# Values of the gated recurrence projected for two heads at once and ahead of their steps, in an eight-core Trainium2 kernel

## The diff under test

The values leave `front`. A new `vproj(pr, t)` projects them for the two heads of a pair and one tile, with x^T as the stationary operand and 256 columns of weights moving, where there were 128. It writes them as bf16 into a tensor in DRAM, and `back` loads the values of its head and tile from there, but for head 0, whose values are copied straight into its tile. A table places the 32 units: pair 0 before the first step and in steps 0 to 6, pair 1 in steps 8 to 15, pairs 2 and 3 in every second step from 16 and from 32; after step 46 no value is projected. The ring of weight tiles goes from 10 to 8, with one tile of double width for the pair's value weights, and the tiles for values from 2 to 3. In the scheduler's model a transfer queues only behind those of its own issuing engine, where all queued behind one another.

```diff
@@ -95,7 +95,7 @@
         ready_t = [0.0] * n
         finish = [0.0] * n
         eng_free = {e: 0.0 for e in self.ENGS}
-        dma_free = 0.0
+        dma_free = {}
         cur_tbl = None
         ready = {e: [] for e in self.ENGS}
         for i in body:
@@ -135,8 +135,8 @@
             if op["dsem"] is not None and op["nbytes"] == 0:
                 finish[i] = t_e + dur + op["lat"]
             elif op["dsem"] is not None:
-                dma_free = max(dma_free, t_e + dur) + op["nbytes"] / DMA_RATE
-                finish[i] = dma_free + op["lat"]
+                dma_free[e] = max(dma_free.get(e, 0.0), t_e + dur) + op["nbytes"] / DMA_RATE
+                finish[i] = dma_free[e] + op["lat"]
             else:
                 finish[i] = t_e + dur + op["lat"]
             order.append(i)
@@ -284,7 +284,8 @@
 
     x_d = din("x", [SEQ, D])
     xt_d = din("xt", [NST, 128, 8 * TS])
-    w1_d = din("w1", [NH, 6, 128, 1024])
+    w1_d = din("w1", [NH, 5, 128, 1024])
+    wv_d = din("wv", [NH // 2, 128, 2048])
     tp_d = din("tp", [8, 4, 128, 2048])
     wm_d = din("wm", [8, 128, 4 * 1024])
     wo_d = din("w_out", [D, D])
@@ -295,6 +296,7 @@
     cst_d = din("cst", [128, NCST])
     out_d = nc.dram_tensor("out", [SEQ, D], F32, kind="ExternalOutput").ap()
     yD = nc.dram_tensor("yD", [8, 128, SEQ], F32, kind="Internal").ap()
+    vD = nc.dram_tensor("vD", [NH, NST, 128, 512], BF16, kind="Internal").ap()
     onD = nc.dram_tensor("onD", [128, NH, SEQ], BF16, kind="Internal").ap()
     mxD = nc.dram_tensor("mxD", [NST, 128, 8, TS], BF16, kind="Internal").ap()
     wmD = nc.dram_tensor("wmD", [8, 128, 4096], BF16, kind="Internal").ap()
@@ -346,8 +348,9 @@
 
         xT = tile("xT", 7 * K, [NST, 8, TS], BF16)
         b = Bump(71 * K, top)
-        NW = 10
+        NW = 8
         Wr = [b(f"W{i}", [8, 128], BF16) for i in range(NW)]
+        Wv = b("Wv", [8, 256], BF16)
         Tp = [b(f"Tp{i}", [8, 2, 128], BF16) for i in range(4)]
         U2 = b("U2", [32, 129], BF16)
         Y2 = b("Y2", [32, 128], F32)
@@ -359,7 +362,8 @@
         Kb = [b(f"Kb{p}", [4, 192], BF16) for p in range(2)]
         K2 = [b(f"Kc{p}", [4, 128], BF16) for p in range(2)]
         og = [b(f"og{p}", [TS], BF16) for p in range(2)]
-        vt = [b(f"vt{p}", [4, 128], BF16) for p in range(2)]
+        vt = [b(f"vt{p}", [4, 128], BF16) for p in range(3)]
+        vst = [b(f"vst{p}", [2, 2, 128], BF16) for p in range(2)]
         Kt = [b(f"Kt{p}", [4, 128], BF16) for p in range(2)]
         Tb = [b(f"Tb{p}", [4, 128], BF16) for p in range(2)]
         Eb = [b(f"Eb{p}", [4], F32) for p in range(2)]
@@ -551,6 +555,9 @@
 
         Wh = {}
 
+        def vwload(pr):
+            load(Wv.all(), wv_d[pr].rearrange("p (k n) -> p k n", k=8), "wv", 128 * 8192, cast=True)
+
         def xload(t, pieces):
             n = 8 // pieces
             for i in range(pieces):
@@ -563,9 +570,11 @@
         load(pp.all(), pp_d, "c1", 128 * NPP * 4)
         load(cst.all(), cst_d, "c0", 128 * NCST * 4)
         xload(0, 4)
-        wq0, wo0, wi0 = [wload(0, q) for q in (0, 2, 3)]
-        Wh[("h", 0)] = [wq0, wf0, wo0, wi0]
-        Wh[("g", 0)] = [wload(0, q) for q in (5, 4)][::-1]
+        wq0 = wload(0, 0)
+        vwload(0)
+        wo0 = wload(0, 2)
+        Wh[("h", 0)] = [wq0, wf0, wo0]
+        Wh[("g", 0)] = [wload(0, q) for q in (4, 3)][::-1]
         for t in range(1, NST):
             xload(t, 1)
         row["on"] = False
@@ -641,15 +650,6 @@
                     P.add("dve", lambda e, o=o, m=m, i2=i2: e.tensor_tensor_scan(
                         out=o, data0=m, data1=i2, initial=1.0, op0=ALU.max, op1=ALU.mult),
                         ks(scanmask, F2.all()), F1.all().k, dur=1.3)
-            ps = newps()
-            for tl in range(4):
-                for kc in range(8):
-                    mm(pv(ps, tl * 128, tl * 128 + 128), xT[t, kc, tl * 128:tl * 128 + 128], wi[kc, :],
-                       kc == 0, kc == 7)
-                if tl % 2 == 1:
-                    yield
-            cp(vt[p].all(), pv3(ps, 4))
-            relps(ps)
             act(F2.all(), F1.all(), AF.Ln)
             yield
             f2v = V(F1.h[:].rearrange("p (b q) -> p b q", b=4), F1.all().k)
@@ -669,9 +669,38 @@
             tt(K2[p].all(), kv[:, 64:192], e2.bc(2, [128, 4, 128]), ALU.mult, eng="pool")
             yield
 
+        def vproj(pr, t):
+            if t == 0 and pr:
+                vwload(pr)
+            for hf in range(2):
+                ps = newps()
+                for i in range(2):
+                    tl = hf * 2 + i
+                    for kc in range(8):
+                        mm(pv(ps, i * 256, i * 256 + 256), xT[t, kc, tl * 128:tl * 128 + 128], Wv[kc, :],
+                           kc == 0, kc == 7)
+                    yield
+                vs, i = ring(vst, "vst")
+                pw = psb[ps][:].rearrange("p (a h n) -> p h a n", a=2, h=2)
+                h0 = 2 * pr if pr else 1
+                if not pr:
+                    cp(vt[t % 3][2 * hf:2 * hf + 2, :], V(pw[:, 0], [("ps", ps)]))
+                n = 2 * pr + 2 - h0
+                cp(vs[2 - n:2, :, :], V(pw[:, 2 - n:2], [("ps", ps)]))
+                relps(ps)
+                dst = vD[h0:h0 + n, t].rearrange("h p n -> p h n")[:, :, hf * 256:hf * 256 + 256]
+                src = vs[2 - n:2, :, :]
+                dma("sp", dst, src.ap.rearrange("p h a n -> p h (a n)"), src.k,
+                    [("vD", h0 + k, t, hf) for k in range(n)], f"vs{i}", 128 * 512 * n)
+                yield
+
         def back(s):
             h, t = divmod(s, 8)
             p = s % 2
+            v = vt[s % 3]
+            if h:
+                load(v.all(), vD[h, t].rearrange("p (a b) -> p a b", a=4), f"vl{s % 3}", 128 * 1024,
+                     reads=[("vD", h, t, 0), ("vD", h, t, 1)])
             ps = newps()
             psv = V(psb[ps][:].bitcast(BF16), [("ps", ps)])
             for bb in range(4):
@@ -689,7 +718,7 @@
             yield
             psK = newps()
             for bb in range(4):
-                mm(pv(psK, bb * 128, bb * 128 + 128), Kt[p][bb, :], vt[p][bb, :], True, True)
+                mm(pv(psK, bb * 128, bb * 128 + 128), Kt[p][bb, :], v[bb, :], True, True)
             yield
             for bb in range(4):
                 if bb == 3 and t == 7:
...
@@ -853,9 +882,9 @@
         def gate(n):
 
             j, q = divmod(n, 2)
-            w = [x for x in Wr if x not in Wh[("h", 7)]][n % 6]
+            w = [x for x in Wr if x not in Wh[("h", 7)]][n % 5]
             src = wmD[j].rearrange("p (s k n) -> p s k n", s=4, k=8)[:, q]
-            load(w.all(), src, f"wg{n % 6}", 128 * 2048, reads=[("wmD", j)])
+            load(w.all(), src, f"wg{n % 5}", 128 * 2048, reads=[("wmD", j)])
             yield
             ps = newps()
             for kc in range(8):
@@ -913,8 +942,12 @@
 
 
         P.epoch = 0
-        run([front(0)])
+        run([front(0), vproj(0, 0)])
         gk = 0
+        vunits = {u: (0, u + 1) for u in range(7)}
+        vunits.update({8 + u: (1, u) for u in range(8)})
+        vunits.update({16 + 2 * u: (2, u) for u in range(8)})
+        vunits.update({32 + 2 * u: (3, u) for u in range(8)})
         convs = []
         ncast = 0
         for s in range(64):
@@ -922,6 +955,8 @@
             gens = [back(s)]
             if s + 1 < 64:
                 gens.append(front(s + 1))
+            if s in vunits:
+                gens.append(vproj(*vunits[s]))
             want = min(64, (s + 1) * 64 // 55)
             gg = []
             while gk < want:
...
```

More of the change, by code:

```diff
@@ L623, in front @@
             if t == 0 and ("h", h) not in Wh:
-                Wh[("h", h)] = [wload(h, q) for q in range(4)]
-            wq, wf, wo, wi = Wh[("h", h)]
+                Wh[("h", h)] = [wload(h, q) for q in range(3)]
+            wq, wf, wo = Wh[("h", h)]
             F0, F1, F2, F3 = F[p]
@@ L707, in back @@
                 c0 = bb * 128
-                mm(pv(psO, c0, c0 + 128), vt[p][bb, :], Am[p][bb, :], True, False)
+                mm(pv(psO, c0, c0 + 128), v[bb, :], Am[p][bb, :], True, False)
                 mm(pv(psO, c0, c0 + 64), Tb[p][bb, :], Qp[p][bb, 0:64], False, False)
@@ L731, in glu @@
             if t == 0 and ("g", j) not in Wh:
-                Wh[("g", j)] = [wload(j, 4), wload(j, 5)]
+                Wh[("g", j)] = [wload(j, 3), wload(j, 4)]
             if t == 5:
@@ L1152, in make_in_maps @@
     wb = blocks(f(w_in)[0]).reshape(8, 8, 128, 1024)
-    w1 = np.ascontiguousarray(np.stack([wb[0], wb[1], wb[3], wb[2], wb[4], wb[5]], axis=1))
-    w1 = w1[:, [0, 1, 2, 3, 4, 5]]
+    w1 = np.ascontiguousarray(np.stack([wb[0], wb[1], wb[3], wb[4], wb[5]], axis=1))
+    wv = wb[2].reshape(4, 2, 128, 8, 128).transpose(0, 2, 3, 1, 4)
+    wv = np.ascontiguousarray(wv).reshape(4, 128, 2048)
     wm = np.stack([wb[6], wb[7], blocks(f(w_conv_out)[0]), blocks(f(w_hg_out)[0])], axis=2)
@@ L1159, in make_in_maps @@
     shared = {
```

(2 more changed lines are left out.)

## What the kernel has to compute

```python
proj = h @ w_in[l]                       # (B, 4096, 8192)
q_in, f_logit, i_in, o_gate, glu_v, glu_g, gate_a, gate_b = jnp.split(proj, IN_SPLITS, axis=-1)
f = lb + (1.0 - lb) * sigmoid(f_logit)   # per head: 128 keys
k = 1.0 - f;  g = log(f);  q = silu(q_in) * 128 ** -0.5
v = i_in                                 # the values: per head 128 columns of x @ w_in
o = hgrn2_recurrence(q, k, v, g)         # S_t = diag(f_t) S_{t-1} + k_t^T v_t, o_t = S_t^T q_t
y_a = (rms_norm(o, hg_norm_g) * silu(o_gate)) @ w_hg_out
u = causal_depthwise_conv(glu_v * sigmoid(glu_g), conv_w, conv_b)
y_b = silu(layer_norm(u, conv_ln_g, conv_ln_b)) @ w_conv_out
mixed = sigmoid(gate_a) * y_a + sigmoid(gate_b) * y_b
h = layer_norm(ALPHA * h + mixed @ w_out, ...)
h = layer_norm(ALPHA * h + (silu(h @ w_g) * (h @ w_u)) @ w_ffn_out, ...)
```

## The kernel as it stood

| | before |
|---|---|
| time, undisturbed run | 2365.13 us |
| profiled execution, its own time | 2367.0 us |
| its span, slowest core | 2365.4 us |
| spans of the 8 cores | 2359.0 to 2365.4 us |
| mean granted TensorE clock of the cores | 0.993 to 0.995 |
| TensorE busy, matmuls | 2293.8 us (97%) x13838 |
| VectorE busy | 1295.3 us (55%) |
| ScalarE busy | 1167.6 us (49%) |
| GpSimd busy | 501.5 us (21%) |
| value projection: matmuls of 128x128 | x2048 |
| hardware queue, issued by SyncE | 224.01 MB |
| software queue, issued by GpSimd | 65.28 MB |

### Profiler output for the unedited kernel

One profiled execution on the slowest core, in us unless ns is written; L12 is line 12 of the kernel. 1 busy time (PEld: TensorE's weight loads), 2 busy tenths in 40 slices (PEclk: granted clock), 3 DMA queues, 4 the chain that ended last, 5 costly groups with the idle time before them and its releaser, 6 DMA issues.

```text
span 2365.4 us, 40427 instructions; the slowest of 8 cores (2359.0 to 2365.4 us)
## 1 busy us (share of the span) xinstructions
PE 2293.8 (97%) x13838; PEld 1146.9 (48%) x13838; DVE 1295.3 (55%) x1919; ACT 1167.6 (49%) x1674; POOL 501.5 (21%) x599
## 2 busy tenths in 40 slices
PE   7999999999999998999999999999999999999998
PEld 3555555555555553444444444444444444444443
DVE  3666665666667666555563543636454545454434
ACT  4777777878888784444442331323223222323220
POOL 4444443444444243333320000000000000000000
PEclk9999999999999998999999999999999999999999
DMA  9585584674654847253335442635444453525340
GB/s 160 95 133 89 93 135 64 117 128 68 121 84 87 199 125 256 80 122 90 92 89 148 132 155 95 187 116 156 139 146 147 124 149 112 162 101 165 90 152 36
DMA packets 132839, 291.86 MB, mean 123 GB/s; under 512 B 40384, under 2 KB 65088, under 8 KB 128832
## 3 DMA queue, kind: packets, MB, share of 16 engines
q1 hardware_dynamic: 114640, 224.01, 30.9%
q0 software_dynamic: 18000, 65.28, 19.3%
HBM read 292.65 MB, written 74.45 MB: 155 GB/s over the span
## 4 chain that ended last, share of the span: by engine, by line
PE 88%; DVE 3%; ACT 3%; issue 3%; DMA 1%; POOL 0%; DVEq 0%; ACTq 0%; SPq 0%; POOLq 0%
PE psb L423 88%; ACT L444 1%; PE psb L428 1%; DMA sb_W<-w 1%; DVE sb_YT L492 1%; ACT sb_F L444 1%; DVE sb_Tb L476 0%; DVE sb_F L641 0%; DVE sb_ub L476 0%; DMA sb_on<-onD 0%; ACT sb_U L444 0%; DMA sb_y<-yD 0%; ACT sb_rso L444 0%; DVE sb_vt L483 0%; POOL sb_F L465 0%
## 5 line engine op out<-in xcount | busy, mean ns | idle before, releaser
L423 PE MATMUL psb<-sb_xT,sb_W 128*128 128x512 bf16 x2688 | 769.1, 382 | 17.3 <-DMA sb_xT<-xt 5.1
L423 PE MATMUL psb<-sb_hT,sb_f1r 128*128 128x512 bf16 x2816 | 694.4, 379 | 0.0
L444 ACT ACT_TABLE_LOAD x279 | 358.0, 1283 | 433.8 <-PE psb L423 260.4
L423 PEld LDWEIGHTS psb<-sb_hT,sb_f1r 128*128 128x128 bf16 x2816 | 275.5, 98 | 332.1
L423 PE MATMUL psb<-sb_W,sb_xT 128*128 128x128 bf16 x2048 | 411.6, 219 | 1.5 <-DVE sb_Am L452 1.5
L423 PEld LDWEIGHTS psb<-sb_xT,sb_W 128*128 128x128 bf16 x2688 | 251.1, 98 | 194.1 <-issue 31.8
L423 PE MATMUL psb<-sb_wf,sb_actb 128*128 128x512 bf16 x1408 | 341.4, 379 | 0.4 <-DVE sb_actb L452 0.2
L423 PE MATMUL psb<-sb_xT,sb_wj 128*128 128x512 bf16 x896 | 269.7, 379 | 2.5 <-ACT sb_hT L444 1.3
L452 DVE TENSOR_TENSOR sb_actb<-sb_sg,psb 128x512 bf16<-128x512 f32 x176 | 118.2, 685 | 245.9 <-PE psb L423 154.7
L444 ACT ACTIVATE sb_sg<-psb 128x512 f32<-128x512 f32 x176 | 102.0, 597 | 290.6 <-PE psb L423 281.9
L423 PEld LDWEIGHTS psb<-sb_W,sb_xT 128*128 128x128 bf16 x2048 | 195.6, 98 | 68.8 <-issue 5.7
(11 more groups left out here) (105 smaller groups left out, 2754.8 us busy)
## 6 DMA issues: line engine op xcount, KB each, us to landing
sb_f1r<-f1D SPq DMA_DIRECT2D x176, 512.0 KB, 4.8
sb_Tp<-tp POOLq DMA_DIRECT2D x32, 512.0 KB, 9.6
yD<-sb_YT SPq DMA_DIRECT2D x32, 512.0 KB, 9.4
sb_y<-yD SPq DMA_DIRECT2D x64, 256.0 KB, 4.0
sb_R<-x SPq DMA_DIRECT2D x32, 512.0 KB, 5.9
out<-sb_R SPq DMA_DIRECT2D x32, 512.0 KB, 2.9
sb_W<-w POOLq DMA_DIRECT2D x47, 256.0 KB, 5.8
f1D<-wf POOLq DMA_DIRECT2D x22, 512.0 KB, 7.1
```

The costliest lines, as they stand in the source:

```text
L423: return P.add("pe", lambda e: e.matmul(o, lhsT=l, rhs=r, start=start, stop=stop), ks(lhsT, rhs), out.k, dur=max(60, fsz(r)) / 2400.0 + 0. ...
L444: return P.add("act", lambda e: e.activation(out=o, in_=i, func=func, **kw), rd, out.k, dur=0.19 + fsz(o) / 1200.0 + 0.09 * ptr, tbl=ACT_S ...
```

## On the chip

The kernel now needs 2.3% more time.

| | before | after |
|---|---|---|
| time, undisturbed runs | 2365.1 to 2367.4 us | 2416.5 to 2419.6 us (one at 2437.0) |
| ratio | 1 | 1.0232, 95% interval 1.0177 to 1.0287 |
| span of the profiled core | 2365.4 us | 2415.3 us |
| TensorE busy, idle in the span | 2293.8, 71.6 us | 2303.3, 112.0 us |
| mean granted TensorE clock of the cores | 0.993 to 0.995 | 0.988 to 0.989 |

Runs in which the cores of a die had a clearly lower granted clock are left out of all times here; where it is lower on a few cores only, as at 2437.0 us (0.973 and 0.976 on two), the run is counted, and the lowest runs are the ones compared. The kernel became slower by about 51 us, outside the predicted range; whether the loss is over 2% is left open by the interval.

A forecast was written before the change was run, and what follows sets the result against it. TensorE was taken to bound the 64 steps of the heads, about 860 of 2365 us. The terms summed as 2365 - 3 - 5 - 2 + 8 = 2363 us, range 2345 to 2382 us.

The forecast's parts named there:

- the strongest way to slower: Heads' steps: ScalarE binds all late steps, so none of 17 times 1.8 us comes back; about 2390 us.
- the transfers through DRAM are small and off the path: Storing and loading the projected values in the heads' steps was claimed to cost nothing; no term in the sum.
- the matmuls: Value projection: 2048 matmuls of 128 columns become 1024 of 256, same columns, weight loads hidden; about 3 us saved.
- the waits for the value tile: Heads' steps: TensorE's waits for the copied value tile, 5.3 us, go because values come a head or more ahead; -5 us.
- the start: First 100 us, TensorE idle 17.8 us: heavier early steps give it work, but the first value weight doubles; -2 us.
- the late steps: Steps 47 to 63 lose value work, but ScalarE nearly ties with TensorE; 0.5 us for each of 17 steps, +8 us.
- the order: The second queue in the scheduler's model reorders all engines; the forecast could not cost it and gave no term.

## Review

### Why the prediction was wrong

The change made the kernel slower by about 51 us, 2365 to 2416.5 us, where 2363 us, no change, had been predicted and even the strongest way to slower was put at 2390 us (2386 us if the other terms of its sum are kept).

**The main cause.** The projected values are copied by VectorE into two staging tiles and stored from there to DRAM. A copy waits until the store of two copies ago has landed, 37.6 us in sum and once for 17.1 us, when a store took 23.9 us among casts and large stores; VectorE's fixed order then holds up the recurrence's mask, and TensorE idles for 18.4 us and resumes mostly at 1.2 GHz. With a third staging tile and the order of all instructions kept, the kernel took 2389.9 us, although the stores landed no sooner: the waits for the staging tiles are worth 26.6 us, more than half of the loss. In another order of instructions, made with one transfer queue in the scheduler's model, the third tile was worth 10 to 14 us (2426.4 to between 2412.0 and 2416.1 us).

**The step that failed** is "the transfers through DRAM are small and off the path". By bytes they are small: 14.7 MB more on the hardware queue (224.01 to 238.70 MB). They were given no term in the sum, where their staging waits measured 26.6 us. Nobody reads the stored values for some eight steps, but the store itself reads the staging tile until it lands, and with two tiles the third copy needs that tile again. The forecast asked how large the transfers are, where the deadline lay in the reuse of the buffer; a store that takes 4.8 us in the median of the stage took 23.9 us near 263 us.

**Right: the matmuls.** It was said that halving the instructions saves no columns and that weight loads are hidden. Matmuls of 256 columns start 110 ns apart, and two of 128 took the same 110 ns. The 3 us for 1024 fewer instructions can't be seen in the busy time, which rose by 9.5 us with the stretches at the low clock. The Trainium skill, page "TensorE: Matmul & The Clock Gate", section "Wait — 56ns, not 53.3ns?", gives a fixed cost of about 2.5 ns for each matmul at the full clock; the 55 ns from start to start of the 128-column matmuls before, where 128 columns at 2.4 GHz are 53.3 ns, agree with it within the 10 ns to which the trace gives starts.

**Right in name, worthless in sum: the waits for the value tile.** It was said that values come so early that TensorE's waits for them go, and the 5.3 us did go. 12.2 us of waits ended by staging copies came in their place, besides the 18.4 us behind the mask.

**Wrong: the start.** Heavier early steps were to fill 2 us of the first 100 us. Idle time there went from 17.8 to 19.7 us; two of TensorE's waits in it, 3.8 and 2.8 us, are on staging copies.

**About right in size, not shown in mechanism: the late steps.** 8 us were counted because steps 47 to 63 have no value projection and ScalarE is nearly as loaded as TensorE. (The kernel before projects the values of a step one step ahead, so 16 steps lose them, not 17.) Behind step 46 and up to the merge idle time rose from 22.2 to 30.6 us, by 8.4 us, and to 33.0 us with three staging tiles. With the last pair of heads projected step by step again, on top of the third tile, it fell to 24.1 us; of these 9 us 5 were lost again in the steps before, which had less to do, and some 5 us of time were won, within the noise of the intervals. That ScalarE sets the pace there is not shown: from the kernel before to the changed one, TensorE's waits behind step 46 that ScalarE ended rose from 6.3 to 9.8 us and those that VectorE ended from 11.6 to 17.0 us. How far the 8.4 us are luck stays open.

**Left out: the order.** The two-queue model was not costed. By itself on the kernel before it costs 7 us (2373 us). Under the change, going back to one queue made the kernel slower still, 2426 us, with 21.4 us of VectorE's waits on stores in the first 100 us, the longest 10.3 us; so its 7 us can't simply be added to the others.

**Open.** With three tiles 24 us remain against the kernel before. About 5 of them go with the last pair's placement, and 7 is what the new order costs on the kernel before; whether these add, and what the rest is, was not separated. The ring of weight tiles, cut from 10 to 8, and the single tile for a pair's value weights were not tried by themselves. Nor is it shown why the DMA engines moved little from 269 to 278 us, with 2.6 MB of SyncE's queue outstanding.

### What to carry to other kernels

A store that is in no hurry still has a deadline: the next write to the buffer it reads from. Before routing a small result through DRAM, count how many copies lie between a copy and the reuse of its tile, and compare the time that they take with the landing time in the most crowded stretch, not with the median (here 23.9 us against 4.8). If the engine that makes the copy also serves a recurrence in a fixed order, the cost of one late store is that of everything behind it, and one more small buffer may be worth more than the matmuls that were to be saved.

### What the runs showed of the hardware that was not expected

Stores of 128 KB landed after 4.8 us in the median of the stage; the one issued at 263.24 us, among some 4 MB of other transfers from both issuing engines, landed after 23.9 us. Just before, from 254 to 263 us, the casts issued by GpSimd took 94.1% of the DMA engines' time and SyncE's transfers 11.4%, though three stores of 512 KB were issued there in that time. SyncE's transfers moved 0.05 MB in the 9 us from 269 us, and 2.24 MB in the 9 us from 281 us, when the casts were nearly through. After 18.4 us without work TensorE was granted 0.64 of its clock over the next 8.2 us, so that 8 matmuls of 512 columns took 3.57 us.
